# Sixteen-head attention: one rounding placed behind the exponentials, and the transposes of two heads placed apart

**Profile.** The page is one execution under the profiler, slowest core; times in us unless marked ns, Lnnn a source line. Parts: engine busy times, 40 slices in busy tenths (PEclk is TensorE's granted clock), DMA queues, the critical chain, the costliest instruction groups (busy, mean ns, idle before and its releaser), DMA issues.

```text
span 1959.8 us, 22691 instructions
## 1 busy us (share of the span) xinstructions
PE 1923.0 (98%) x9056; PEld 1552.4 (79%) x9056; DVE 954.8 (49%) x1671; ACT 724.1 (37%) x1180; POOL 737.9 (38%) x313
## 2 busy tenths in 40 slices
PE   9999999999999888999999999999999999999998
PEld 7777888888888666788888888887777888888887
DVE  6662654441035433455444202798676755555202
ACT  6554422222233434432222223434664343333221
POOL 2333244444443212324444445243212444444442
PEclk9999999999999999999999999999999999999999
DMA  4512122232332222222232233232111222222222
GB/s 160 172 65 77 63 95 98 96 99 96 97 108 76 76 65 66 87 74 90 96 99 96 97 97 125 88 106 75 55 33 54 97 96 97 97 97 97 97 97 86
DMA packets 53305, 178.61 MB, mean 91 GB/s; under 512 B 5808, under 2 KB 8000, under 8 KB 52944
## 3 DMA queue, kind: packets, MB, share of 16 engines
q1 hardware_dynamic: 46928, 165.14, 25.7%
q10 hardware_dynamic: 6272, 12.02, 1.8%
HBM read 175.00 MB, written 6.33 MB: 93 GB/s over the span
## 4 chain that ended last, share of the span: by engine, by line
PE 93%; DVE 2%; ACT 2%; issue 1%; DMA 0%; SPq 0%; POOL 0%; DVEq 0%; ACTq 0%
PE bank L413 26%; PE bank L415 25%; PE bank L414 25%; PE bank L1563 2%; PE bank L1594 1%; ACT probsB L462 1%; PE bank L1548 1%; PE bank L1169 1%; PE bank L1163 1%; PE bank L1164 1%; PE bank L2024 1%; PE bank L1526 1%; PE bank L857 1%; PE bank L912 1%; PE bank L1046 1%
## 5 line engine op out<-in xcount | busy, mean ns | idle before, releaser
L393 POOL TENSOR_TENSOR wlo<-raw,whi 128x1024 fp32r<-128x1024 f32 x284 | 682.7, 2405 | 1180.6 <-ACT whi L388 1180.6
L388 ACT ACTIVATE whi<-raw 128x1024 fp32r<-128x1024 f32 x286 | 302.8, 1059 | 900.6 <-PE bank L415 869.2
L413 PE MATMUL bank<-hh,whi 128*128 128x512 f32 x1344 | 527.1, 392 | 1.2 <-DVE tmp L526 1.2
L415 PE MATMUL bank<-hh,wlo 128*128 128x512 f32 x1344 | 523.3, 389 | 0.0
L414 PE MATMUL bank<-hl,whi 128*128 128x512 f32 x1344 | 523.2, 389 | 0.0
L413 PEld LDWEIGHTS bank<-hh,whi 128*128 128x128 f32 x1344 | 252.3, 188 | 63.3 <-issue 9.8
L415 PEld LDWEIGHTS bank<-hh,wlo 128*128 128x128 f32 x1344 | 252.3, 188 | 52.6
L414 PEld LDWEIGHTS bank<-hl,whi 128*128 128x128 f32 x1344 | 252.4, 188 | 51.9 <-issue 0.5
L526 DVE TENSOR_TENSOR tmp<-bank,rs 128x512 f32<-128x512 f32 x154 | 105.3, 689 | 237.5 <-PE bank L415 223.5
L413 PE MATMUL bank<-fh,whi 128*128 128x512 f32 (+1 forms) x504 | 194.5, 386 | 0.0
L415 PE MATMUL bank<-fh,wlo 128*128 128x512 f32 (+1 forms) x504 | 194.4, 386 | 0.0
(11 more groups left out here) (304 smaller groups left out, 2501.6 us busy)
## 6 DMA issues: line engine op xcount, KB each, us to landing
raw<-stream SPq DMA_DIRECT2D x307, 512.0 KB, 3.4
bias_scratch<-rel_scratch ACTq DMA_DIRECT2D x1, 4096.0 KB, 18.3
biasB<-bias_scratch ACTq DMA_DIRECT2D x16, 256.0 KB, 2.8
w<-w_in ACTq DMA_DIRECT2D x2, 1024.0 KB, 6.0
x<-x_in SPq DMA_DIRECT2D x3, 512.0 KB, 9.6
out<-y SPq DMA_DIRECT2D x8, 128.0 KB, 2.0
out<-y ACTq DMA_DIRECT2D x8, 128.0 KB, 2.3
x<-x_in SPq DMA_DIRECT2D x2, 256.0 KB, 6.2
```

The lines of the kernel that those rows point to most:

```text
L388: e.activation(slot[u][0][:, :], raw[u % 2][:, :], ACT.Copy).then_inc(*w_hi.done(u))
L393: e.tensor_tensor(slot[u][1][:, :], raw[u % 2][:, :], slot[u][0][:, :].bitcast(F32), ALU.subtract)\
L413: e.matmul(o, wh, h, start=first, stop=False)
L415: return e.matmul(o, wl, h, start=False, stop=last)
```

**Starting point.**

| | before |
|---|---|
| median of 3 runs | 1962.55 us (1960.85 to 1962.93) |
| the profiled execution | 1961.92 us, span 1959.8 us |
| granted TensorE clock, mean | 0.994 |
| PE busy | 1923.0 us (98%) |
| DVE, ACT, POOL busy | 954.8 us, 724.1 us, 737.9 us (49%, 37%, 38%) |
| chain of work that ended last | PE 93%, DVE 2%, ACT 2%, issue 1% |
| sixteen-head pairs: PE idle behind DVE in front of transposes (line 1548) | 18.6 us in 22 waits |

**Reference program.**

```python
q = (h @ w_q).reshape(B, n_c, CHUNK, B_HEADS, B_HEAD_DIM)
s = jnp.einsum('bnqhd,bnkhd->bnhqk', q, k_band, preferred_element_type=jnp.float32)
s = s * (B_HEAD_DIM ** -0.5) + bias[None, None]
s = jnp.where(valid[None, :, None, None, :], s, -jnp.inf)
p = jax.nn.softmax(s, axis=-1).astype(v_band.dtype)
o = jnp.einsum('bnhqk,bnkhd->bnqhd', p, v_band).reshape(B, S, B_HEADS * B_HEAD_DIM)
```

**Change tried.** The transposes of a pair, which stood together before block 3 of the query unit, are asked for in two places: the first head's before block 2, the second head's before block 5. On ScalarE, one rounding per pair stands between the pair's exponentials (with the issue of the bias loads) and its copies out of PSUM, and one stays behind the copies; before, both stood behind the copies, and so ahead of the next pair's exponentials. One rounding less is done ahead of the first pair and one more in the last pair, so that their number stays.

```diff
-    def pair_transposes_pe(e, n, probs, banks=TURNED_IN):
+    def pair_transposes_pe(e, n, probs, banks=TURNED_IN, heads=(0, 1)):
 
         for t in ORDER:
             e.wait_ge(*stats.at(((n, 1), "min", t)))
-        for h in range(2):
+        for h in heads:
...
-        for _ in range(3):
+        for _ in range(2):
             round_unit(e)
...
-            def transposes():
-                if p:
+            def transposes(heads=(0, 1)):
+                if p and 1 in heads:
                     e.wait_ge(*low.at(("B", p - 1)))
-                pair_transposes_pe(e, ("B", p), probsB)
+                pair_transposes_pe(e, ("B", p), probsB, heads=heads)
             if more:
                 project(e, 5, hh, hl, ("kB", p + 1))
                 e.wait_ge(*stats.at(((("B", p), 1), "min", 1)))
-                project(e, 6, h2h, h2l, ("qB", p + 1), between={3: transposes})
+                project(e, 6, h2h, h2l, ("qB", p + 1), between={2: lambda: transposes((0,)), 5: lambda: transposes((1,))})
...
             if more:
                 load_bias(e, p + 1, 0)
                 load_bias(e, p + 1, 1)
+            round_unit(e)
             if p:
                 e.wait_ge(*mixed.at(("B", p - 1)))
             pair_spread_act(e, ("B", p), PTB)
             if more:
-                round_unit(e)
                 round_unit(e)
```

**Effect.** Run time went down by 1.7%.

| | before | after |
|---|---|---|
| median | 1962.07 us (1960.85 to 1962.93, 4 runs) | 1928.61 us (1928.06 to 1929.03, 4 runs) |
| ratio | | 0.983, 95% interval 0.9813 to 0.9847 |
| span of the profiled execution | 1959.8 us | 1926.9 us |

The kernel is 33.5 us faster.

A forecast was written before the change was run, and what follows sets the result against it. TensorE, busy 98% of the span, was taken to set the end; 22 us from six pairs and 5 to 6 from the first made 27.5, less 1 for switches: 1936 us, 8 times in 10 between 1929 and 1945.

The forecast's parts named there:

- The main cause: Sixteen-head stage: a rounding waiting for the key projection delays each pair's exponentials; moved, both heads normalised near 689.5 us.
- the length of the transposes without the wait: Sixteen-head stage: twenty transposes of a pair at the faster row's pace, 1.38 us for nine, take 3.1 us.
- The six pairs: Six pairs between the value products at 657.42 and 791.91 us: 18.8 us each instead of 22.4, 22 us less.
- a slow pair: Pair looked at in the sixteen-head stage: gives back 3.9 us; pairs with transposes already at the faster pace about 3.1.
- The first pair: First pair of the sixteen-head stage: same wait plus an exponential-table load, should give some 5 to 6 us.
- One microsecond: Taken off the 27.5 us gain for the extra switch between products and transposes on TensorE.
- The way to the slower side: Copies out of PSUM, behind the rounding, too late for value products: 23.3 us a pair, about 1968 us; slower 0.02.
- The last pair: Last pair of the sixteen-head stage: other work around its transposes, so it gives nothing.

**Why the direction was right and the size was not.**

**The main cause was forecast rightly.** The prediction said that ScalarE's rounding waits for the key unit and holds up the exponentials behind it, so that TensorE runs out of work in front of the transposes. That is what the chip shows. In the pair looked at before the change, ScalarE began the exponentials at 690.65 us, behind the rounding at 689.68, though the first minimum was there at about 683.4. With the rounding moved alone, and the transposes left together before block 3, the kernel took 1927.79 us, the whole gain; with the split of the transposes alone, and the rounding where it had been, it took 1961.46 us against 1961.54 before (median of 17 runs). After the change the exponentials of a pair follow DVE's minima, both heads are normalised 1.21 us before the first transpose is asked for, and TensorE has no wait in front of a transpose, where there were 18.6 us in 22 waits.

**The split of the transposes does nothing for the time.** The prediction did not set the two parts apart. Moving the rounding already has both heads ready before block 3, so there is nothing left for the split to cover; it costs 0.06 us a pair (18.04 us with it, 17.98 without).

**The step that failed was the length of the transposes without the wait: 3.1 us for the twenty of a pair were forecast, 2.18 came, and a pair took 18.04 us instead of 18.8.** The 3.1 us came from a row of nine that took 1.38 us. That row begins behind a wait, so it holds the first transpose's full latency and DVE's pace: of the nine at 719.19 us only four begin in the first 0.6 us, while DVE's normalising runs to 719.53; twenty that are ready begin 0.109 us apart. It shows the same 1.38 us in the kernel before with its waits filled with products and the clock at 1.00, so it was not the clock that stretched it. The six pairs gave 26.25 us where 22 were forecast: 4.3 of the 7.4 us by which the time was missed. (The forecast's own figures, 3.9 us for a slow pair and 3.1 for the others, three of each, add to 21.0 and not 22; with 2.18 in place of 3.1 they would have given 0.92 more a pair, 26.5.)

**The first pair was put at 5 to 6 us and gave 6.65.** Its wait was the longest, 3.40 us, with a load of the exponential's table on ScalarE, 1.28 us, ahead of it; that load now runs at 635.55 us, under TensorE's work. Of the 6.65 us 1.41 came back in the kernel before when its waits were filled and the clock held. The Trainium skill, "ScalarE: Activation LUTs", section "What ACT_TABLE_LOAD costs", gives about 1283 ns for the load; the trace agrees, with 1.28 us.

**One microsecond was taken off for extra switches between products and transposes.** The cost is 0.06 us a pair, about 0.4 us over seven pairs. What is left of the 7.4 us, about 1, lies between medians and profiled executions: the median that the prediction started from and the one after (1962.55 and 1928.61 us) are 33.9 us apart, the two spans 32.9.

**The half clock was not named.** The prediction read the slower pairs only as slower transposes; as it counted from those pairs' own late ends, the clock's share was in its sum all the same, by luck. In three of the six pairs before, the granted clock fell (to 0.50, 1.2 GHz, in the one looked at closely) after TensorE had stood idle for about 2 us and then again for shorter times around the heads' transposes; the second head's transposes and the first products behind them ran at half speed, and these pairs took 22.8 to 23.3 us instead of 21.84. When the waits of the kernel before were filled with products whose results nothing uses, each of the six pairs took about 21.85 us, no clock below 1.00 was granted, and the kernel took 1956.1 us: 5.4 us came back, 4.8 of them seen in the first pair and these six, with the exponentials as late as ever. Without the idle time the clock does not fall here. The Trainium skill, "TensorE: Matmul & The Clock Gate", section "HAM oscillation — how this bites in real kernels", describes a loop in which every wait of TensorE ends with the clock throttled and the work behind it starts slow. The trace agrees only in part: 0.50 was granted behind the waits of the pair looked at closely, but only three pairs in six fell below 1.00.

**The way to the slower side did not open.** The prediction's rival, about 1968 us, was that the copies out of PSUM, now behind the rounding, would come too late for the value products. They wait for TensorE instead, 0.74 and 1.75 us in the pair looked at after the change: the rounding is over 0.74 us before the first transposes are ready to be copied.

**Nothing was given back.** The last pair takes 16.62 us before and after, and the three terms in the sixteen-head stage (6.65 us for the first pair, 26.25 for the next six and 0 for the last) make up the whole 32.9 us between the two spans.

**What to carry to other kernels.**

On an engine that works in program order, look at what stands behind an instruction that waits for a buffer to come free: work that the busiest engine needs soon should stand ahead of it, and a prefetch that is needed a stage later can stand behind. To size what a wait is worth, take the length of the work from a place where it runs without waiting (the last pair of the kernel before showed twenty transposes in 2.18 us, at 804.28 us), not from a merged row that begins behind the wait. And if TensorE's idle time is only moved or joined into one longer piece, count on the clock: in the profiled execution with the transposes split and the rounding left in its place, a pair at full clock saved 0.37 us, and the pairs where the clock fell lost 1.2 to 2.1 us (23.04 to 23.95 us against 21.84).

**What the runs showed of the hardware that was not expected.**

Idle gaps of about 2 us in TensorE, inside a stage that otherwise keeps it busy, were enough for the clock to fall in some pairs and not in others: with the same order of work the pair from 657.42 us kept a granted clock of 1.00 and the next had 0.93. With the transposes split, the rounding left in its place and the wait in one piece of 2.66 us, four of six pairs of the profiled execution were below 1.00 (0.86, 0.86, 0.86, 0.93), though two with the same order of work stayed at 1.00. What decides between them is not settled by these runs. Adding matmuls made the kernel faster: with its waits filled, the kernel before holds 81 more of them and took 5.4 us less (1956.1 us against 1961.54).
